# State-space mixer: the meta tokens and the first 128 tokens as one chunk of 144

**Trace summary.** One profiled execution on the slowest core, in us unless ns is written; L12 is line 12 of the kernel. 1 busy time (PEld: TensorE's weight loads), 2 busy tenths in 40 slices (PEclk: granted clock), 3 DMA queues, 4 the chain that ended last, 5 costly groups with the idle time before them and its releaser, 6 DMA issues.

```text
span 1621.1 us, 31561 instructions
## 1 busy us (share of the span) xinstructions
PE 1599.0 (99%) x12654; PEld 1540.3 (95%) x12654; DVE 1153.3 (71%) x1971; ACT 962.7 (59%) x1753; POOL 330.2 (20%) x299
## 2 busy tenths in 40 slices
PE   8999999999999999999999999999999999999998
PEld 7999999999998899999999999999999999999997
DVE  7999997555578865556776757766688767785665
ACT  6788976544466765554766645544466765664444
POOL 0011113234442333336311201000240111100000
PEclk9999999999999999999999999999999999999999
DMA  6544445555534456566545535556565445355563
GB/s 210 181 149 143 158 136 164 182 170 171 181 104 120 116 186 197 182 183 186 157 144 170 175 124 163 177 179 179 172 199 156 142 133 156 126 161 185 184 191 118
DMA packets 76833, 263.78 MB, mean 163 GB/s; under 512 B 8544, under 2 KB 12048, under 8 KB 76560
## 3 DMA queue, kind: packets, MB, share of 16 engines
q1 hardware_dynamic: 76688, 261.77, 52.6%
HBM read 260.63 MB, written 1.10 MB: 161 GB/s over the span
## 4 chain that ended last, share of the span: by engine, by line
PE 80%; DVE 10%; ACT 3%; issue 3%; POOL 2%; DMA 0%; DVEq 0%; SPq 0%; POOLq 0%; ACTq 0%
PE pb L157 79%; DVE WL L176 3%; DVE TMP L188 2%; DVE SCR L188 2%; DVE SCR L176 1%; PE pb L160 1%; POOL X L176 1%; ACT SCR L167 1%; ACT WH L166 1%; POOL SQ L176 1%; ACT SCR L166 0%; ACT HNH L166 0%; POOL SCR L176 0%; ACT L173 0%; ACT SQ L166 0%
## 5 line engine op out<-in xcount | busy, mean ns | idle before, releaser
L176 DVE TENSOR_TENSOR WL<-RAW,WH 128x1024 fp32r<-128x1024 f32 (+4 forms) x504 | 598.4, 1192 | 8.8 <-ACT WH L166 8.4
L166 ACT ACTIVATE WH<-RAW 128x1024 fp32r<-128x1024 f32 (+4 forms) x504 | 504.9, 1004 | 135.2 <-PE pb L157 132.7
L157 PE MATMUL pb<-HNH,WH 128*128 128x256 f32 (+1 forms) x1992 | 576.5, 289 | 0.9 <-issue 0.5
L157 PE MATMUL pb<-HNH,WL 128*128 128x256 f32 (+1 forms) x1992 | 564.7, 283 | 0.0
L157 PE MATMUL pb<-HNL,WH 128*128 128x256 f32 (+1 forms) x1992 | 564.4, 283 | 0.0
L157 PE MATMUL pb<-ASH,WH 128*128 128x256 f32 (+2 forms) x1392 | 401.4, 288 | 2.2 <-DVE WL L176 1.9
L157 PE MATMUL pb<-ASH,WL 128*128 128x256 f32 (+2 forms) x1392 | 395.6, 284 | 0.0
L157 PE MATMUL pb<-ASL,WH 128*128 128x256 f32 (+2 forms) x1392 | 395.1, 284 | 0.0
L157 PEld LDWEIGHTS pb<-HNH,WH 128*128 128x128 f32 x1992 | 375.7, 189 | 7.4 <-issue 2.4
L157 PEld LDWEIGHTS pb<-HNL,WH 128*128 128x128 f32 x1992 | 374.8, 188 | 2.0
L157 PEld LDWEIGHTS pb<-HNH,WL 128*128 128x128 f32 x1992 | 376.1, 189 | 0.0
(11 more groups left out here) (173 smaller groups left out, 1872.1 us busy)
## 6 DMA issues: line engine op xcount, KB each, us to landing
RAW<-in_w_gu SPq DMA_DIRECT2D x88, 512.0 KB, 4.1
RAW<-in_w_up SPq DMA_DIRECT2D x64, 512.0 KB, 4.2
RAW<-in_w_down SPq DMA_DIRECT2D x64, 512.0 KB, 3.6
RAW<-in_w_ssd SPq DMA_DIRECT2D x48, 512.0 KB, 3.6
RAW<-in_w_xkv SPq DMA_DIRECT2D x32, 512.0 KB, 4.2
RAW<-in_w_mlin SPq DMA_DIRECT2D x24, 512.0 KB, 3.7
RAW<-in_w_sbqkv SPq DMA_DIRECT2D x24, 512.0 KB, 3.6
RAW<-in_w_fd SPq DMA_DIRECT2D x22, 512.0 KB, 3.6
```

The lines of the kernel that those rows point to most:

```text
L157: return self.eng.matmul(o, l, r, start=start, stop=stop, skip_group_check=skip) if self.eng else Nothing()
L166: return self.eng.activation(o, i, f, bias=bias, scale=scale)
L176: return self.eng.tensor_tensor(o, a, b, op) if self.eng else Nothing()
```

**Old kernel.**

| what | value |
|---|---|
| time, median of 3 runs | 1623.43 us (1622.91 to 1623.44) |
| span of the profiled execution, first to last instruction | 1621.1 us (its own time is not among the three) |
| TensorE products (PE) | busy 1599.0 us, 99% of the span |
| TensorE weight loads (PEld) | 1540.3 us, 95% |
| VectorE (DVE) | 1153.3 us, 71% |
| ScalarE (ACT) | 962.7 us, 59% |
| GpSimd (POOL) | 330.2 us, 20% |
| mean granted TensorE clock | 0.998 of full speed |

**Computes.**

```python
    a_cs = jnp.cumsum(a_dt, axis=-1)                      # within a chunk
    decay = jnp.exp(jnp.where(causal, a_cs[..., :, None] - a_cs[..., None, :], -jnp.inf))
    cb = jnp.einsum('bclgn,bcsgn->bcgls', c_c, b_c)
    y_diag = jnp.einsum('bcgjls,bcsgjp->bclgjp', cb[:, :, :, None] * decay, xdt)

    decay_to_end = jnp.exp(a_cs[..., -1:] - a_cs).transpose(0, 1, 4, 2, 3)
    states = jnp.einsum('bclgn,bclgjp->bcgjpn', b_c, xdt * decay_to_end[..., None])
    chunk_decay = jnp.exp(a_cs[..., -1])

    def step(carry, inp):
        st, dec = inp
        return carry * dec[..., None, None] + st, carry
    ...
    y_off = jnp.einsum('bclgn,bcgjpn->bclgjp', c_c, prev) * decay_from_start[..., None]
    y = (y_diag + y_off).reshape(bsz, n_chunks * SSD_CHUNK, SSD_D_INNER)[:, pad:]
    y = y + xs.astype(f32) * jnp.repeat(d_skip.astype(f32), SSD_HEAD_DIM)
    g = (y * jax.nn.silu(z.astype(f32))).reshape(bsz, L, SSD_GROUPS, SSD_D_INNER // SSD_GROUPS)
```

**Modification.** The meta tokens and the next 128 tokens become one chunk of 144 columns. Its rows are still handled as 16 and 128 (tiles 0 and 1), since a tile has at most 128 rows: the rows of the meta tokens now reach over 144 columns, those of the next 128 tokens over their own 128. The product of both into y is accumulated in one PSUM tile, as is the one state that chunk 2 reads. Gone are the state of the meta tokens alone, its decay and addition, the scaled C of chunk 1 and the take of 16 columns. Preparation of tile 0 moves from step 1 to step 2, next to that of tile 1; apply of both is at step 5, behind the preparation of tile 2. PSUM bank 4 and the second half of bank 6 hold tile 0's transposes and C times B.

```diff
+        cbm = [carve(144), carve(128), carve(128)]
+        EE = [carve(4, 144), carve(4, 128), carve(4, 128)]
-        STA = carve(2, 256)
+        STA = carve(256)
...
+        REACH = (144, 128, 128)
...
         def pe_prepare(q, g, i):
...
-            q.matmul(b[0:L, 0:L], G[:, 2, o:o + L], G[:, 3, o:o + L], True, True)
+            q.matmul(c, G[:, 2, o:o + L], G[:, 3, o:o + REACH[i]], True, True)
...
         def pe_apply(q, g, i):
...
-            for h in range(4):
-                o_ = yb[64 * (h % 2):64 * (h % 2) + 64, 128 * (h // 2):128 * (h // 2) + L]
-                t = q.matmul(o_, xdt[0:L, z, 64 * h:64 * h + 64], E4[0:L, h, 0:L], True, i == 0)
-                if i:
-                    t = q.matmul(o_, STA[:, i - 1, 64 * h:64 * h + 64], CE[:, 128 * h:128 * h + 128], False, True)
+            for c in range(2):
+                if i == 1:
+                    for h in (2 * c, 2 * c + 1):
+                        q.matmul(yb[64 * (h % 2):64 * (h % 2) + 64, 144 * c:144 * c + 144], xdt[0:16, 0, 64 * h:64 * h + 64],
+                                 EE[0][0:16, h, :], True, False)
+                    for h in (2 * c, 2 * c + 1):
+                        t = q.matmul(yb[64 * (h % 2):64 * (h % 2) + 64, 144 * c + 16:144 * c + 144],
+                                     xdt[:, 1, 64 * h:64 * h + 64], EE[1][:, h, :], False, True)
+                else:
+                    for h in (2 * c, 2 * c + 1):
+                        o_ = yb[64 * (h % 2):64 * (h % 2) + 64, 144 * c:144 * c + 128]
+                        q.matmul(o_, xdt[:, 2, 64 * h:64 * h + 64], EE[2][:, h, :], True, False)
+                        t = q.matmul(o_, STA[:, 64 * h:64 * h + 64], CE[:, 128 * h:128 * h + 128], False, True)
...
-                q.matmul(sbk[:, 0:256], btk[:, i, :], xdd[:, i, :], True, True).then_inc(*sps(g, i))
+                q.matmul(sbk[:, 0:256], btk[:, 0, :], xdd[:, 0, :], True, False)
+                q.matmul(sbk[:, 0:256], btk[:, 1, :], xdd[:, 1, :], False, True).then_inc(*sps(g))
...
         def pe_ssd_core(q, g, k):
-            if k == 1:
+            if k == 2:
                 pe_prepare(q, g, 0)
-            elif k == 2:
                 pe_prepare(q, g, 1)
-            elif k == 3:
-                pe_apply(q, g, 0)
             elif k == 5:
+                pe_prepare(q, g, 2)
                 pe_apply(q, g, 1)
-                pe_prepare(q, g, 2)
             elif k == 7:
                 pe_apply(q, g, 2)
...
         def act_ssd_core(q, g, k):
             if k == 1:
-                act_prepare(q, g, 0)
+                act_decay(q, g, 0)
             elif k == 2:
-                act_prepare(q, g, 1)
+                act_decay(q, g, 1)
             elif k == 3:
-                q.wait_ge(*sps[g, 0])
...
+                act_bt(q, g, 0)
+                act_bt(q, g, 1)
+            elif k == 5:
+                act_decay(q, g, 2)
+            elif k == 6:
+                q.wait_ge(*sps[g])
...
+                q.activation(STA[:, :], banks[6][:, 0:256], ACT.Copy).then_inc(*sta(g))
...
         def dve_take(q, g, i):
...
-                q.tt(STA[:, 1, :].rearrange("p (h d) -> p h d", h=4), STA[:, 0, :].rearrange("p (h d) -> p h d", h=4),
-                     bl(dec[:, 4 * g:4 * g + 4], 64), ALU.mult).then_inc(*stv(g))
...
-                q.tt(STA[:, 1, :], STA[:, 1, :], banks[6][:, 0:256], ALU.add).then_inc(*sta1(g))
...
         def dve_ssd_core(q, g, k):
-            if k == 1:
+            if k == 2:
                 dve_prepare(q, g, 0)
-            elif k == 2:
+            elif k == 3:
                 dve_weigh(q, g, 0)
                 dve_prepare(q, g, 1)
-            elif k == 3:
+            elif k == 4:
                 dve_weigh(q, g, 1)
-                dve_take(q, g, 0)
...
         def pool_ssd(q):
-                    if k in (2, 5):
-                        i = 1 if k == 2 else 2
-                        o, L = TILES[i]
+                    if k == 5:
+                        o, L = TILES[2]
```

More of the change, by code:

```diff
@@ L23 @@
 _at = 0
-for _n, _w in [("eps", 1), ("one", 1), ("lnmix", 16), ("ones", 128), ("ident", 128), ("tri", 128), ("convw", 128),
+for _n, _w in [("eps", 1), ("one", 1), ("lnmix", 16), ("ones", 128), ("ident", 128), ("tri", 144), ("convw", 128),
                ("convb", 32), ("dtb", 1), ("dsel", 12), ("alog", 1), ("ssdd", 16), ("ssdn", 16), ("lnmlp", 16),
@@ L361, in pe_bank_free @@
             elif (name, r, m) == ("ssdo", 1, 3):
-                q.wait_ge(*sta1[7])
+                q.wait_ge(*sta[7])
             elif AT["ssd", 0, FIRST] <= i - 3 <= AT["ssd", 0, 47]:
@@ L532, in build_program @@
         dte = carve(2, 32)
-        dec = carve(32)
         aex = carve(1)
-        cbm = carve(2, 128)
-        xdt = carve(2, 256)
+        cbm = [carve(144), carve(128), carve(128)]
+        xdt = carve(3, 256)
         xdd = carve(2, 256)
         btk = carve(2, 128)
-        EE = carve(2, 512)
+        EE = [carve(4, 144), carve(4, 128), carve(4, 128)]
         CE = carve(512)
-        STA = carve(2, 256)
+        STA = carve(256)
         ROWS = carve(2, 4, T1)
@@ L558, in build_program @@
         yps, sps = sig("y_ps"), sig("state_ps")
-        sta0, stv, sta1 = sig("state0"), sig("state1_decayed"), sig("state1")
+        sta = sig("state_copied")
         ytake, gated, vrow = sig("y_taken"), sig("y_gated"), sig("y_normed")
@@ L582, in ssd_cores, with x_rows @@
             return c[::-1] if n < 50 else c
-        def ssd_tile(g, i):
-            o, L = TILES[i]
[L586 to L591, removed]
+        REACH = (144, 128, 128)
+        def x_rows(i):
+            return (banks[4][:, 0:256], banks[4][:, 256:384]) if i == 0 else (banks[3][:, 128:384], banks[3][:, 384:512])
         def pe_dt_core(q, k):
@@ L604, in pe_dt_core @@
                 for i, (o, L) in enumerate(TILES):
-                    q.matmul(b[0:L, 64 * i:64 * i + 32], cc("tri", 0, L, 0, L), adk[0:L, i, :], True, True)
-                    t = q.matmul(b[:, 64 * i + 32:64 * i + 64], cc("ones", 0, 128, 0, L), adk[0:L, i, :], True, True)
-                t.then_inc(*dtp(1))
+                    q.matmul(b[0:L, 64 * i:64 * i + 32], cc("tri", 0, L, 0, L), adk[0:L, i, :], True, i != 1)
+                    if i == 1:
+                        q.matmul(b[:, 64:96], cc("ones", 0, 128, 0, 16), adk[0:16, 0, :], False, True)
@@ L609, in pe_prepare @@
+                q.matmul(b[:, 96:128], cc("ones", 0, 128, 0, 16), adk[0:16, 0, :], True, False)
+                q.matmul(b[:, 96:128], cc("ones"), adk[:, 1, :], False, True).then_inc(*dtp(1))
         def pe_prepare(q, g, i):
-            o, L, z = ssd_tile(g, i)
+            o, L = TILES[i]
             G = G6[:, g % 3]
[L612 to L616, removed]
-            else:
-                q.wait_ge(*(btkd[p] if p[1] < 2 else xdtd[p]))
@@ L619, in pe_prepare @@
-            q.wait_ge(*silu[6 * g + 3])
-            q.matmul(b[0:L, 0:L], G[:, 2, o:o + L], G[:, 3, o:o + L], True, True)
-            q.transpose(b[0:L, 128:256], G[:, 0, o:o + L], cc("ident"))
-            t = q.transpose(b[0:L, 256:384], G[:, 1, o:o + L], cc("ident"))
+            xb, bb = x_rows(i)
+            if i:
+                c = banks[3][:, 0:128]
+                if i == 1 and g:
+                    q.wait_ge(*xdtd[g - 1, 2])
+                elif i == 2:
+                    q.wait_ge(*btkd[g, 1])
+                    q.wait_ge(*xdtd[g, 1])
+            else:
+                c, L = banks[6][:, 256:400], 128
+                if g:
+                    q.wait_ge(*btkd[g - 1, 0])
+                    q.wait_ge(*xdtd[g - 1, 0])
+                    q.wait_ge(*sta[g - 1])
+                else:
+                    q.wait_ge(*dtd["to_end", 1])
+                    q.wait_ge(*dta["acs", 2])
+                q.wait_ge(*silu[6 * g + 3])
@@ L623, in pe_prepare @@
+            q.matmul(c, G[:, 2, o:o + L], G[:, 3, o:o + REACH[i]], True, True)
+            q.transpose(xb[:, 0:128], G[:, 0, o:o + L], cc("ident"))
+            t = q.transpose(xb[:, 128:256], G[:, 1, o:o + L], cc("ident"))
             if i < 2:
-                t = q.transpose(b[0:L, 384:512], G[:, 2, o:o + L], cc("ident"))
+                t = q.transpose(bb, G[:, 2, o:o + L], cc("ident"))
             t.then_inc(*prep_b(g, i))
         def pe_apply(q, g, i):
-            o, L, z = ssd_tile(g, i)
@@ L629, in pe_apply @@
             yb, sbk = banks[5], banks[6]
[L630 to L633, removed]
-            q.wait_ge(*weighed[g, i])
-            q.wait_ge(*xdtd[g, i])
-            if i:
-                q.wait_ge(*(sta0[g] if i == 1 else sta1[g]))
-                q.wait_ge(*cem[g, i])
-            for h in range(4):
-                o_ = yb[64 * (h % 2):64 * (h % 2) + 64, 128 * (h // 2):128 * (h // 2) + L]
-                t = q.matmul(o_, xdt[0:L, z, 64 * h:64 * h + 64], E4[0:L, h, 0:L], True, i == 0)
-                if i:
-                    t = q.matmul(o_, STA[:, i - 1, 64 * h:64 * h + 64], CE[:, 128 * h:128 * h + 128], False, True)
```

(120 more changed lines are left out.)

**After the run.** Change in run time: +0.89%.

The changed kernel takes 1638.13 us (median of 4 runs, 1635.03 to 1639.60) against 1623.43 us before: 1.0089 times, with a 95% interval of 1.0078 to 1.0101. It is slower by 14.7 us. The profiled execution spans 1633.2 us against 1621.1 us; it is the fastest of the changed kernel's four (1635.03 us, mean granted clock 0.994), and the other three, 1637.45 to 1639.60 us, were granted 0.991 to 0.993.

What follows compares the result with a forecast made beforehand. VectorE and TensorE, both full, were taken to bound the kernel, the smaller saving setting the gain. Eight groups at 0.35 to 0.5 us give about -3.4 us, passed on by later stages: 1620.0 us, range 1616.5 to 1623.0 us.

Steps and rivals of the forecast that it cites:

- Both full engines are relieved, and the smaller saving sets the gain: From 120 us VectorE and TensorE are both full; gain must come from both, bounded by the smaller: 0.35 to 0.5 us a group.
- The saving on VectorE: Two state steps and the 16-column take go, weighing, mask and take grow: net 0.45 us busy time, rather 0.35 us a group.
- TensorE's saving: Carried-state products and the meta tokens' short core go, other products grow: net about 0.45 us less a group.
- The wider weighing costs 0.6 us more: On VectorE, weighing the meta tokens grows from 64 to 576 columns, estimated at 0.6 us more a group.
- ScalarE has slack, so nothing of it is on the path: ScalarE, busy 16.41 of 20 us, loses one 512-column exponential and gains as much on 16 rows: nothing on the path.
- GpSimd has slack as well: GpSimd is busy 3.53 us in the 20 us from 120 us, so it was counted as having slack.
- The way to the other side: In-order VectorE waits at takes for TensorE's longer core: 1 us a group, less the gain, about 1628 us; slower chance 0.10.

**Why the prediction was wrong.**

The main cause first. The change also moved pieces of VectorE's work one step later (a step is one block of the projection, behind which every engine does its share of a group). In the new order VectorE, which sets the pace in this stage, is held up for 3.0 us a group, against 0.53 us before. With the weighing of the 128 tokens' rows put back one step alone the kernel took 1627.8 us instead of 1638.1; with the preparation of the meta tokens' rows back as well it took 1625.3 us. The arithmetic of the joined chunk is in all three; so 12.8 of the 14.7 us come from where these two pieces stand.

- *Both full engines are relieved, and the smaller saving sets the gain.* The saving on VectorE was real and nearly of the forecast size: what a group takes apart from waits fell by 0.25 to 0.3 us (24.2 to 23.9 us), against 0.35 forecast. The step that failed is the next one, that this sum becomes time. It counted the work of each engine, put the waits between engines at nothing, and left out the order: where the weighing, the preparation and the state steps stood had kept VectorE clear of the others. In place of nothing the waits grew by 2.5 us a group. TensorE's saving, forecast at 0.45 us, depends on the order as well. By the starts of its products, without its waits, everything but the projection took 6.4 us a group before; in the new order at full clock it takes about 5.85 us (the joined application 3.0 us of it), but with the preparation of the meta tokens' rows back in its old place it is 6.4 us again.
- *The wider weighing costs 0.6 us more.* The weighing of the meta tokens' rows went from 0.21 to 0.74 us, 0.53 more. This term held.
- *ScalarE has slack, so nothing of it is on the path.* Wrong. ScalarE is busy some 80% of the time, but from the end of the taps (the short convolution) at step 5 to the root that VectorE's Newton step needs it works 6.6 us without a gap; before it was 6.3 us, without the copy of the state. Before, VectorE filled that time with the two steps on the carried state (0.8 us) and the preparation of the meta tokens' rows (0.9 us). The change removed the one and moved the other, so VectorE arrives 0.94 us early; with the preparation moved back this wait was gone. Work was taken out of a stretch that another engine's chain bounds.
- *GpSimd has slack as well.* It has, but it and VectorE get in each other's way when both read two operands in SBUF. Before, GpSimd began to multiply C by its decay while VectorE read PSUM, and cost it 0.53 us. GpSimd is ready 1.1 us after the taps in both kernels, but with the state steps gone VectorE begins the next weight split (the subtraction that makes the low part of a block's weights) 1.0 us after them and not 1.75 us. So GpSimd waits for the split to end and then makes the silu step behind it (the last operation of silu, 128x272) wait 1.11 us. The weighing at step 4 pushes a second silu step into GpSimd's addition of squares, 0.57 us. In the kernel before, with the weighing alone moved late, the kernel took 1627.0 us and the group grew by just that, 0.58 us. The Trainium skill states the rule, in "SBUF — State Buffer", section "Who interferes with whom": a VectorE instruction with two inputs in SBUF contends with a GpSimd instruction that reads SBUF; the ports that they share are an exclusive lock, and the order of issue decides which of the two blocks the other. The trace agrees: the silu step takes 0.43 us free and 1.54 us blocked, 0.44 us again when GpSimd's multiplication is cut to 8 columns; a take, which reads y from PSUM, took the same 0.60 us in the kernel before whether GpSimd multiplied beside it or not.
- *The way to the other side: VectorE waits at each take for TensorE's longer core.* The direction was priced at 1628 us and given a chance of 0.10, but not by this wait. VectorE does not wait at the take; it waits for TensorE's preparation, 0.42 us a group.

TensorE's idle time looked like the cause and is the smaller part. It waits 1.35 us at the application for the late weighing, its clock halves for some three and a half microseconds, and so it is late with the next preparation. Filling that time with six constant products kept the clock at 2.4 GHz in all groups but one, and the kernel took 1635.0 us (1634.4 to 1637.2) against 1638.1 (1635.0 to 1639.6): 3.1 of the 14.7 us by the medians, with ranges that overlap. A group became 0.46 us shorter, of 2.26 us lost. Taking one loss away at a time was no measure either: with GpSimd's multiplication cut the kernel took 1635.7 us, although 1.1 us a group had been freed, since VectorE then waited for ScalarE instead.

What stays open: the last 2.1 us over the kernel before, with both pieces put back. By VectorE's steps a group there is 0.62 us longer than before: the larger collision (1.11 against 0.53 us) and a 0.3 us wait for a split, less the saving. No run took these away in that order, and none put back the rest of the order. The profiled execution of the changed kernel, its fastest, shows 12.1 of the 14.7 us; its other executions were granted a lower clock, and no trace shows where they lost the rest.

**What to carry to other kernels.**

Where an engine is full to 98%, ask of every removed step what it kept apart: the trace of before shows which other engine starts next to it, and which wait it fills. A change of arithmetic and a change of order are two changes; keep the order at first, and move steps one by one. In a loop of several engines the loss found first in the trace (here TensorE's wait and its clock) may lie beside a second of nearly the same length, so test a cause by restoring it alone and by what then ends the wait.

**What the runs showed of the hardware.**

- A GpSimd operation that finds VectorE in a subtraction of two SBUF tiles shows its waiting in its own length: the multiplication of C took 1.28 us where it came first, 2.24 us where it came second, and 1.15 us with 8 columns in place of 512. VectorE's loss behind it depends on when it starts: 0.53 us (on a weight split) where it had started 0.6 us earlier, beside a PSUM read, and 1.11 us (on the silu step) where it had waited for a split to end.
- TensorE's clock fell to 1.2 GHz after idle times of 1.35 to 2.2 us in front of the application of the joined chunk, and stayed there for some three and a half microseconds. After waits of 0.4 and 0.5 us there, and after 1.1 us in front of the kernel before's application (with its weighing moved late), it stayed at 2.4 GHz. With six constant products in the idle time it stayed up after 0.88 us of idle time left and fell after 0.98 us, in one group. So the length of the idle time alone did not decide: 1.11 us did no harm in one kernel, and 0.98 us did in another.
